# Hybrid trunk layer on eight cores: the second down projection in plain fp32, two k blocks in the column halves of the array

**Trace summary.** One profiled execution on the slowest core, in us unless ns is written; L12 is line 12 of the kernel. 1 busy time (PEld: TensorE's weight loads), 2 busy tenths in 40 slices (PEclk: granted clock), 3 DMA queues, 4 the chain that ended last, 5 costly groups with the idle time before them and its releaser, 6 DMA issues.

```text
span 729.8 us, 7420 instructions; the slowest of 8 cores (725.9 to 729.8 us)
## 1 busy us (share of the span) xinstructions
PE 613.4 (84%) x2980; PEld 501.4 (69%) x2980; DVE 486.5 (67%) x528; ACT 289.0 (40%) x298; POOL 197.3 (27%) x122
## 2 busy tenths in 40 slices
PE   1029999999999999999999958999979963777784
PEld 0017888888888888888888958997758843555653
DVE  3898565546455355546353388756875888999996
ACT  4516332232223223212222233554465763655572
POOL 0690011001011010111000069922252022936530
PEclk9999999999999999999999988999999996889898
DMA  8962574464554654655624450354895899998300
GB/s 229 331 228 57 164 240 165 181 227 149 201 195 157 225 179 167 217 196 207 222 96 137 140 175 22 117 173 172 246 341 206 260 344 358 340 324 282 123 0 14
DMA packets 26434, 142.43 MB, mean 195 GB/s; under 512 B 3088, under 2 KB 3472, under 8 KB 14496
## 3 DMA queue, kind: packets, MB, share of 16 engines
q1 hardware_dynamic: 18336, 112.60, 46.2%
q0 software_dynamic: 8064, 29.36, 10.8%
HBM read 141.69 MB, written 0.26 MB: 195 GB/s over the span
## 4 chain that ended last, share of the span: by engine, by line
PE 65%; DVE 24%; issue 4%; DMA 3%; ACT 2%; SPq 1%; DVEq 0%; ACTq 0%
PE bank L1119 20%; PE bank L1120 19%; PE bank L1121 19%; DMA raw<-in_w_stream 3%; PE bank L1125 2%; PE bank L1126 2%; DVE rawx_lo L680 2%; DVE tmpA L713 2%; DVE whi L677 2%; DVE tmpB L988 2%; DVE tmpB L922 2%; DVE raw_lo L680 2%; DVE rawa_lo L680 2%; DVE xT_lo L680 1%; DVE h L720 1%
## 5 line engine op out<-in xcount | busy, mean ns | idle before, releaser
L1119 PE MATMUL bank<-h,whi 128*128 128x512 f32 (+1 forms) x416 | 161.9, 389 | 44.9 <-DVE h L720 44.9
L680 DVE TENSOR_TENSOR raw_lo<-raw,whi 128x2048 fp32r<-128x2048 f32 (+1 forms) x41 | 91.9, 2241 | 149.9 <-ACT whi L443 149.9
L1120 PE MATMUL bank<-h,whi 128*128 128x512 f32 (+1 forms) x416 | 160.2, 385 | 0.0
L443 ACT ACTIVATE whi<-raw 128x2048 fp32r<-128x2048 f32 (+1 forms) x45 | 84.3, 1875 | 160.6 <-DMA raw<-in_w_stream 160.6
L1121 PE MATMUL bank<-h,raw_lo 128*128 128x512 f32 x352 | 140.6, 399 | 0.0
L1119 PEld LDWEIGHTS bank<-h,whi 128*128 128x128 f32 x416 | 80.8, 194 | 65.3 <-issue 32.2
L388 POOL DMA_DIRECT2D ada_ring<-in_ada_t x56 | 29.8, 532 | 275.8 <-DVE ada_ring L725 275.8
L1120 PEld LDWEIGHTS bank<-h,whi 128*128 128x128 f32 x416 | 81.0, 195 | 16.2
L1121 PEld LDWEIGHTS bank<-h,raw_lo 128*128 128x128 f32 x352 | 67.0, 190 | 16.2
L1119 PE MATMUL bank<-hid,whi 128*128 128x512 f32 (+1 forms) x220 | 77.1, 350 | 0.0
L1120 PE MATMUL bank<-hid,whi 128*128 128x512 f32 (+1 forms) x220 | 76.9, 349 | 0.0
(11 more groups left out here) (271 smaller groups left out, 1174.7 us busy)
## 6 DMA issues: line engine op xcount, KB each, us to landing
raw<-in_w_stream SPq DMA_DIRECT2D x48, 1024.0 KB, 7.3
ada_ring<-in_ada_t POOLq DMA_DIRECT2D x56, 512.0 KB, 6.4
rawx<-in_w_stream SPq DMA_DIRECT2D x19, 1024.0 KB, 8.7
pro_w<-in_ada_t SPq DMA_DIRECT2D x8, 1024.0 KB, 23.1
xT<-in_w_stream SPq DMA_DIRECT2D x6, 1024.0 KB, 11.5
rawh<-in_w_stream SPq DMA_DIRECT2D x6, 1024.0 KB, 10.1
rawa<-in_w_stream SPq DMA_DIRECT2D x6, 1024.0 KB, 14.6
rawfox<-in_w_stream SPq DMA_DIRECT2D x4, 1024.0 KB, 12.4
```

The costliest lines, as they stand in the source:

```text
L443: act.activation(hi_of(n), raw_of(n), ACT.Copy).then_inc(split_hi, 1)
L680: dve.tensor_tensor(lo_of(n), raw_of(n), hi_of(n).bitcast(F32), ALU.subtract).then_inc(split_done, 1)
L1119: pe.matmul(out_, a[0], b[0], start=first, stop=False)
L1120: pe.matmul(out_, a[0], b[1], start=False, stop=False)
```

**Timings so far.**

| | us |
|---|---|
| median of 3 runs | 730.9 (730.47 to 730.91) |
| profiled execution, span of the slowest core | 729.8 (the cores: 725.9 to 729.8) |
| profiled execution, its own time beside the span | not listed; the median is 1.1 above the span |
| TensorE matmuls busy | 613.4 (84%) |
| VectorE busy | 486.5 (67%) |
| ScalarE busy | 289.0 (40%) |
| GpSimd busy | 197.3 (27%) |
| HBM read | 141.69 MB, 195 GB/s over the span |

**Computes.**

```python
def swiglu(h, w_gate, w_up, w_down):
    return (jax.nn.silu(h @ w_gate) * (h @ w_up)) @ w_down
...
        h = modulate(rms_norm(x, norm_ffn2[layer]), sh3, sc3)
        x = x + 0.5 * gt3[:, None, :] * swiglu(h, ffn2_w_gate[layer], ffn2_w_up[layer],
                                               ffn2_w_down[layer])
    return rms_norm(x, norm_final)
```

**Change tried.** The down projection of the second SwiGLU (steps 52 to 62) takes the weights as they landed, in plain fp32, and `hid2` as one fp32 tensor. A stationary operand has the 64 own tokens, so 64 columns; the block `kk` = 0 writes partitions 0 to 63 of the bank and `kk` = 1 writes 64 to 127. `sum_parts` then adds the two blocks' sums as it added hi and lo before. Four matmuls a step instead of eight, no split of these eleven slots, and no rounding of `hid2`: `hid2_product` writes it and releases TensorE. The slots 53 and 57 leave `POOL_LO`.

```diff
-POOL_LO = tuple(N_FFN1 + m for m in (1, 6, 9, 11, 14, 17, 20, 22, 28, 32, 35, 37, 40, 42, 45, 47, 50, 53, 57))
+POOL_LO = tuple(N_FFN1 + m for m in (1, 6, 9, 11, 14, 17, 20, 22, 28, 32, 35, 37, 40, 42, 45, 47, 50))
...
-        hid2 = sb("hid2", [P, FB, 2, OWN], F32R, where=post)
+        hid2 = sb("hid2", [P, FB, OWN], where=post)
+        sb("hid2_rest", [P, FB * OWN], where=post)
...
-                if m - 4 in TURN2_AT:
-                    hid2_hi_part(TURN2_AT[m - 4])
...
-                if m + 4 < N_POST and m + 4 != HI_LATER and slot(m + 4) not in HI_DVE:
+                if m + 4 < M_DOWN2 and m + 4 != HI_LATER and slot(m + 4) not in HI_DVE:
                     hi(slot(m + 4))
...
             def hid2_product(i):
-                c = chunk_cols(i)
+                c, nb, f0 = chunk_cols(i), CHUNKS[i][0] // P, CHUNKS[i][1] // P
                 dve.wait_ge(t_used, 12 + i)
                 dve.wait_ge(silu_done, i + 1)
-                dve.tensor_tensor(tmpB[:, 1, c], tmpB[:, 1, c], tmpB[:, 0, c], ALU.mult).then_inc(hid2_mul, 1)
-
-            def hid2_lo(i):
...
+                dve.tensor_tensor(hid2[:, f0:f0 + nb, :], tmpB[:, 1, c].rearrange("p (f t) -> p f t", f=nb),
+                                  tmpB[:, 0, c].rearrange("p (f t) -> p f t", f=nb), ALU.mult).then_inc(hid2_ready, 1)
...
-                if m - 5 in TURN2_AT:
-                    hid2_lo(TURN2_AT[m - 5])
...
-                if m + 4 < N_POST and slot(m + 4) not in POOL_LO:
+                if m + 4 < M_DOWN2 and slot(m + 4) not in POOL_LO:
                     lo(slot(m + 4))
...
+            def down2(m, n):
+
+                k_first = 2 * (m - M_DOWN2)
+                pe.wait_ge(hid2_ready, min(k_first // 4 + 1, 6))
+                for c, bank in enumerate((0, 5)):
+                    for kk in range(2):
+                        last = pe.matmul(banks[bank][kk * E_:(kk + 1) * E_, :], hid2[:, k_first + kk, :],
+                                         raw_of(n)[:, kk * D + c * T:kk * D + (c + 1) * T], start=m == M_DOWN2, stop=m == N_POST - 1)
+                    if c == 0 and m == N_POST - 1:
+                        last.then_inc(first_half, 1)
+                return last.then_inc(slot_used, 1)
...
-                pe.wait_ge(*split(slot(m)))
+                pe.wait_ge(*(split(slot(m)) if m < M_DOWN2 else landed(slot(m))))
```

More of the change, by code:

```diff
@@ L241, in build @@
         own_copied, own_scaled, x2_ready, own_hi, own_ready = sem("own_copied"), sem("own_scaled"), sem("x2_ready"), sem("own_hi"), sem("own_ready")
-        gate_summed, silu_done, hid2_mul, hid2_hi, hid2_ready = sem("gate_summed"), sem("silu_done"), sem("hid2_mul"), sem("hid2_hi"), sem("hid2_ready")
+        gate_summed, silu_done, hid2_ready = sem("gate_summed"), sem("silu_done"), sem("hid2_ready")
         half_added, half_squared = sem("half_added"), sem("half_squared")
@@ L582, in silu_chunk @@
                 act.activation(tmpB[:, 0, c], tmpB[:, 0, c], ACT.Silu).then_inc(silu_done, 1)
[L584 to L588, removed]
             def after(m):
@@ L1358, in products @@
                     return last.then_inc(slot_used, 1)
-                if M_BRB <= m < M_GU2 or m >= M_DOWN2:
+                if m >= M_DOWN2:
+                    return down2(m, n)
+                if M_BRB <= m < M_GU2:
                     if m < M_BRA:
@@ L1368, in products @@
                         pe.wait_ge(pt_evac, 6)
-                    elif m < M_GU2:
+                    else:
                         src, k_first, n_k, bank2 = m_hl, 2 * (m - M_OUT), KC, (0, 5)
                         pe.wait_ge(merged, 1 + k_first // 4)
-                    else:
-                        src, k_first, n_k, bank2 = hid2, 2 * (m - M_DOWN2), FB, (0, 5)
-                        pe.wait_ge(hid2_ready, min(k_first // 4 + 1, 6))
                     k_zero = 2 if m < M_BRA else 0
@@ L1379, in products @@
                             last = mm_own(banks[bank2[c]][:, :], src[:, k, :, :], w(n, kk * D + c * T, T), k == k_zero, k == n_k - 1)
-                        if c == 0 and m in (M_BRA, M_GU2 - 1, N_POST - 1):
+                        if c == 0 and m in (M_BRA, M_GU2 - 1):
                             last.then_inc(first_half, 1)
```

**Outcome.** Run time went down by 1.4%.

The changed kernel takes 720.7 us (median of 4 runs, 720.08 to 725.03) where the kernel before takes 730.7 (4 runs, 730.47 to 730.91): a ratio of 0.986 with an interval of 0.983 to 0.990, so 10 us faster. The forecast was 718.9, in a range of 715.5 to 728, and the time lies inside it. The slowest core of the profiled execution is now core 1.

The account below looks back on a forecast made before the run. The prediction took VectorE's splits and products, alternating with GpSimd's, to bound the end. From a 729.8 us span it took 8.4 for the down projection and 3.6 for its earlier start, giving 717.8, plus 1.1: 718.9 us, range 715.5 to 728.

Parts of the forecast that it names:

- Part 1: Down projection, steps 52 to 62: VectorE loses nine splits of 2.28 us, and nothing on it is then late.
- Part 2: TensorE's down projection: column halves run together, 1.76 us a step, stage 20.1 instead of 28.5 us, a gain of 8.4.
- lower bound: TensorE's down step: 1.72 us if the two column halves run two by two.
- upper bound: TensorE's down step: 3.44 us if the matmuls run one after another.
- The estimate of 2.2 us a step: TensorE's down step by the skill page's 2.38x efficiency for three column tiles: 723.5 us in all.
- rival 2: Down projection: halves overlap only in part, weight loads not hidden; 2.5 us a step, 726.8 us; chance 0.15.
- Part 3: Steps before the down projection: ScalarE's rounding and VectorE's subtraction go, so it starts at 686.8 instead of 690.40, 3.6 earlier.
- Rival 1: Halves run together but early steps stay, down projection starts at 690.4: gain 8.4, 722.5 us; chance 0.22.
- rival 3: Down projection: halves take turns, 3.44 us a step, 737.3 us, slower; chance 0.17 including the low clock.

Follow-up runs that it names:

- single-half kernel: Changed kernel with both k blocks of a down step in partitions 0 to 63, so the same column half: 738.4 us, ratio 1.009.
- reordered kernel: Changed kernel with each down step's four matmuls ordered lower, lower, upper, upper half instead of lower and upper in turn: 720.5 us, ratio 0.985.

**Why the prediction came out as it did.**

**What bounded the kernel.** Right. VectorE's splits with GpSimd's turns between them bounded the end: without them TensorE has no gap in the stage. In the steps ahead of it, putting two small instructions a chunk back returned the waits of the earlier trace rows (4.82 us for 4.83, 3.60 for 3.62, 4.75 for 4.77).

**Part 1, the splits.** Right as put. No wait of TensorE stands in the stage; VectorE is busy 1.48 of 19.60 us. The products of chunks 4 and 5 came at 688.41 and 692.51 (said: near 688 and 694), a dozen microseconds ahead of their steps.

**Part 2, TensorE's new work.** 1.73 us a step against 1.76, the stage 19.8 against 20.1. The value at the lower bound was the one, and the single-half kernel shows the upper bound to be real: 31.05 / 9 = 3.45 a step. Of the reason given, different partitions and different weights, the second alone is not enough: in one half, records with different weights followed each other at 0.43 us. A load of 0.14 us for each half every 0.43 us stays hidden. The estimate of 2.2 us a step, from three column tiles, was too slow. What the reasoning left out is how TensorE deals matmuls to the halves. When I had to say it, for the reordered kernel, I took it to go strictly in order, and the theory with the slower time missed: order matters only beyond the one waiting matmul that TensorE passes. The Trainium skill ("TensorEngine Tiling (Array Packing)", Key Properties) says that tiles run independently: the trace agrees, nine steps in 15.60 us against 31.05 in one half. The Trainium skill ("TensorE: Matmul & The Clock Gate", The mechanism) says that matmuls start and end in program order; the rows at 695.02 and 695.87 differ, and the measurement decides. The Trainium skill's rule in the same section, that loads overlap matmuls in flight only where the row group differs, stood beside rival 2 and is contradicted too: both halves use all rows, and the step is no longer than its records. (The section also lets a load into the background weight buffer run ahead; which buffer the loads here went to is not shown.) The measured factor between one half and two is 31.05 / 15.60 = 1.99.

**Part 3, the early steps.** The size was right, the path mostly. Counted from VectorE's split of slot 43, the down projection was to start 32.3 us behind it and starts 32.6 behind, 3.4 us earlier than before for a forecast of 3.6. On the way: the product of chunk 1 held by GpSimd at 663.77 (said: yes), TensorE's wait of 4.24 us ahead of step 46 (said 4.3) and the low clock behind it (0.50 in 671 to 675), none ahead of step 49, GpSimd's split of step 50 at 677.28 (said 677.3). Two things missed. ScalarE's copy for step 47 started at 660.66, not 658.5, since step 42's last matmul came later: TensorE stayed at the low clock longer on this core (0.58 in 656.5 to 660.4; the earlier trace rows have the high rate's records by 658.17), and the meeting took place all the same because VectorE's split of 657.16 ran to 663.8. And VectorE's split of step 51 was held to 5.54 us by GpSimd's of step 50, which I had given 2.2; its slack hid it. Also, I counted this term as a gain of the early steps alone. The kernel before with only the rounding moved shows that it is not: with the down steps' splits still there it is lost again at 683.66.

**The sum.** In span, from the split of slot 43 to the end, it was 75.3 us and became 63.5: 11.8 less, 12.0 forecast. The early steps gave 3.4 (3.6 forecast) and the stage 8.7 (8.4), and behind the last matmul, where nothing was to change, 10.9 us became 11.2; why is not shown. The forecast's miss of 1.8 us in the median has three parts. The span of the slowest core is 718.5 for 717.8, most of it because this core reaches slot 43 half a microsecond later (654.96 for 654.48), which the change does not explain. An execution's own time beside its span, which no row before the change gave, is 720.44 - 718.5 = 1.9 us and not the 1.1 that I took from a median and a span of different runs: that term was mis-sized by 0.8. And the median is 0.3 above the profiled execution. In whole spans the gain went from 7.6 to 15.2 us by core, with a mean of 11.9. That spread is in when a core reaches slot 43, since from there on the eight cores of either kernel agree within 0.4 us. So when the slowest core happens to get there is worth as much as the third part, and that the median came so close is in part luck.

**The rivals.** Rival 1 (the early steps stay) had 722.5; with the rounding and the rest of hid2 restored a core takes 3.4 us more from slot 43 on (the ratios are 0.990 and 0.986), so the term exists. Rival 2 and rival 3 are excluded by the pairs of loads and by the single-half kernel, which gave rival 3's time within 1.1 us: 738.4 for 737.3.

**What to carry to other kernels.**

Where an activation has 64 columns, two k blocks side by side in the array's column halves took plain fp32 at no more than the split kind costs (1.73 us a step here, where eight matmuls at 0.23 were 1.84), and every split of the weights went. It paid here because VectorE's and GpSimd's splits were on the path, and it would not have paid if the blocks had shared one half. Ask of each small instruction that stands in front of a copy, or on VectorE while GpSimd wants its turn, what starts behind it: two instructions of 0.4 us a chunk were worth 3.4 us here, while moving one of them in the kernel before gave nothing. And when one wall falls, look at the next before counting: spread over gate and up, the same edit gave some 23 us more, and there the weights' 340 GB/s became the wall, so that the seven steps added last gave nothing measurable.

**What the runs showed of the hardware.**

TensorE starts a matmul of the idle column half past one that waits for the busy half, but not past two: four in a half by turns cost 1.77 us a step, eight 2.6, one by turns 1.72. A plain fp32 matmul of 512 columns in one half is two records at 0.43 us, and two halves double that rate in full. TensorE's granted clock fell to 0.50 behind an idle time of 4.24 us in the changed kernel, as behind those of the kernel before, and stayed at 1.00 through 20 us of half-array matmuls in pairs. Where VectorE's and GpSimd's two-operand work met, a product of 0.4 us took 4.83 (663.77) and a split of 2.28 us took 5.54 (679.11).
